# ScalarE rounds the next product's weights ahead of a block's row work, and the gate weights are asked for earlier

## The edit

ScalarE rounds one more unit, the fourth of the next product, ahead of the row work of zb and of za in each half; without it that unit's rounding stood behind the row work. SP asks for the gate weights of the second direction of each half three units earlier in its order of loads.

```diff
@@ ScalarE @@
                 for k in stream(f"zb{g}"):
                     if k in (1, 2):
                         roots(g, 1, (2 * k - 2, 2 * k - 1))
+                split_to(UNITS[f"zb{g}"][-1] + 1 + RING)
                 for j in range(4):
                     w.wait_ge(*zb_in.at(g, j))
...
             for g in range(2):
                 for k in stream(f"za{g}"):
                     pass
+                split_to(UNITS[f"za{g}"][-1] + 1 + RING)
                 for j in range(4):
                     w.wait_ge(*za_in.at(g, j))
...
@@ SP @@
-            load_to(UNITS["gb0"][0] + AHEAD + RAW)
+            load_to(UNITS["xb0"][1] + AHEAD + RAW)
             w.wait_ge(*gate_mm.at(0, 0, 1, 3))
             load_gates(0, 1)
             up_to("zb0")
             w.wait_ge(*gate_mm.at(0, 1, 1, 3))
             load_gates(1, 0)
-            load_to(UNITS["gb1"][0] + AHEAD + RAW)
+            load_to(UNITS["xb1"][1] + AHEAD + RAW)
             w.wait_ge(*gate_mm.at(1, 0, 1, 3))
             load_gates(1, 1)
```

## The program it belongs to

```python
def even_layer(x, norm_pre, norm_post, w_in, conv_w, conv_b, gate_w, gate_b, lam, sc_w, w_out):
    h = rmsnorm_2(x, norm_pre)
    proj = h @ w_in                                  # 1024 x 6144
    xa, za, xb, gb, gc, zb = split(proj)             # 1024 columns each
    ua = centred_dwconv(xa, conv_w, 2) + conv_b
    ya = rg_lru(ua, gate_w[0], ..., False) + rg_lru(ua, gate_w[1], ..., True)
    ya = ya * silu(za)
    yb = gb * centred_dwconv(gc * xb, sc_w, 1) * silu(zb)
    y = concatenate([ya, yb]) @ w_out
    return x + rmsnorm_2(y, norm_post)

def rg_lru(u, gate_w, gate_b, lam, reverse):
    r, i = sigmoid(u @ gate_w + gate_b)              # 8 heads, 128 x 128 each
    a = exp(-8 * r * softplus(-lam))
    b = sqrt(1 - a * a) * (i * u)
    return linear_scan(a, b, reverse)                # h[t] = a[t] * h[t-1] + b[t]
```

## Baseline

| | before |
|---|---|
| median of 3 runs | 1909.9 us (1908.96 to 1912.99) |
| profiled execution | 1909.39 us, span 1907.3 us |
| PE busy | 1829.6 us, 96% of the span |
| DVE, ACT, POOL busy | 42%, 39%, 41% |
| chain that ended last | PE 82%, DVE 10%, ACT 3% |
| mean granted clock | 0.986 |
| PE busy, 1350 to 1370 us | 11.81 of 20 us, clock 0.83 |
| PE busy, 1490 to 1510 us | 11.87 of 20 us, clock 0.74 |

### Its profile

One profiled execution on the slowest core, in us unless ns is written; L12 is line 12 of the kernel. 1 busy time (PEld: TensorE's weight loads), 2 busy tenths in 40 slices (PEclk: granted clock), 3 DMA queues, 4 the chain that ended last, 5 costly groups with the idle time before them and its releaser, 6 DMA issues.

```text
span 1907.3 us, 20381 instructions
## 1 busy us (share of the span) xinstructions
PE 1829.6 (96%) x8018; PEld 1440.3 (76%) x8018; DVE 799.9 (42%) x1389; ACT 749.3 (39%) x1176; POOL 777.5 (41%) x360
## 2 busy tenths in 40 slices
PE   7999999999999999899999999999899899999987
PEld 6687768888888786388888888777677688767665
DVE  3594442211221199732200211587677422245563
ACT  4523344322332366454312332444244332454432
POOL 3343214444444379634444444344444343433211
PEclk9999999999999999999999999999999899999998
DMA  5232113333233232022333332322322232322101
GB/s 184 67 99 78 56 35 93 97 98 100 88 100 99 85 103 78 0 78 88 100 100 99 100 97 91 121 69 77 109 83 73 77 100 69 108 74 66 56 22 44
DMA packets 100094, 160.31 MB, mean 84 GB/s; under 512 B 7296, under 2 KB 30208, under 8 KB 100000
## 3 DMA queue, kind: packets, MB, share of 16 engines
q1 hardware_dynamic: 100000, 159.02, 26.8%
HBM read 156.90 MB, written 2.10 MB: 83 GB/s over the span
## 4 chain that ended last, share of the span: by engine, by line
PE 82%; DVE 10%; ACT 3%; issue 3%; POOL 1%; DMA 1%; SPq 0%; POOLq 0%; DVEq 0%; ACTq 0%
PE bank L585 24%; PE bank L587 24%; PE bank L586 24%; PE bank L834 2%; PE bank L877 1%; POOL w_lo L2319 1%; DVE gla_state L2235 1%; DVE rg_t L2022 1%; DVE rg_t L2033 1%; DVE rg_i L2029 1%; DVE rg_sq L2021 1%; PE bank L665 1%; PE bank L1031 1%; PE bank L1014 1%; ACT prob L1252 1%
## 5 line engine op out<-in xcount | busy, mean ns | idle before, releaser
L2319 POOL TENSOR_TENSOR w_lo<-w_raw,w_hi 128x1024 fp32r<-128x1024 f32 (+1 forms) x286 | 690.2, 2419 | 1075.7 <-ACT w_hi L1129 1075.6
L585 PE MATMUL bank<-x_hi,w_hi 128*128 128x512 f32 (+1 forms) x1264 | 507.7, 402 | 18.1 <-POOL w_lo L2319 16.3
L1129 ACT ACTIVATE w_hi<-w_raw 128x1024 fp32r<-128x1024 f32 (+1 forms) x286 | 299.6, 1054 | 562.2 <-PE bank L587 556.5
L586 PE MATMUL bank<-x_lo,w_hi 128*128 128x512 f32 (+1 forms) x1264 | 494.9, 392 | 0.0
L587 PE MATMUL bank<-x_hi,w_lo 128*128 128x512 f32 (+1 forms) x1264 | 494.6, 391 | 0.0
L585 PEld LDWEIGHTS bank<-x_hi,w_hi 128*128 128x128 f32 (+1 forms) x1264 | 238.3, 188 | 77.8 <-POOL w_lo L2319 17.2
L586 PEld LDWEIGHTS bank<-x_lo,w_hi 128*128 128x128 f32 (+1 forms) x1264 | 238.5, 189 | 54.4 <-issue 5.1
L587 PEld LDWEIGHTS bank<-x_hi,w_lo 128*128 128x128 f32 (+1 forms) x1264 | 238.0, 188 | 52.0 <-issue 0.2
L585 PE MATMUL bank<-w_hi,f_hi 128*128 128x512 f32 x512 | 200.0, 391 | 0.0
L587 PE MATMUL bank<-w_hi,f_lo 128*128 128x512 f32 x512 | 199.3, 389 | 0.0
L586 PE MATMUL bank<-w_lo,f_hi 128*128 128x512 f32 x512 | 199.2, 389 | 0.0
(11 more groups left out here) (270 smaller groups left out, 2081.6 us busy)
## 6 DMA issues: line engine op xcount, KB each, us to landing
w_raw<-in_mlp_w SPq DMA_DIRECT2D x128, 512.0 KB, 3.7
w_raw<-in_even_w_in SPq DMA_DIRECT2D x48, 512.0 KB, 3.8
w_raw<-in_dsa_w_in SPq DMA_DIRECT2D x28, 512.0 KB, 3.6
w_raw<-in_odd_w_in SPq DMA_DIRECT2D x24, 512.0 KB, 3.6
w_raw<-in_conv_w_pw SPq DMA_DIRECT2D x32, 256.0 KB, 3.0
w_raw<-in_even_w_out SPq DMA_DIRECT2D x16, 512.0 KB, 4.2
w_raw<-in_dsa_w_out SPq DMA_DIRECT2D x8, 512.0 KB, 3.8
w_raw<-in_conv_w_pw SPq DMA_DIRECT2D x8, 512.0 KB, 3.7
```

Source lines behind the costliest of these rows:

```text
L585: e.matmul(o, sh, mh, start=first, stop=False)
L586: e.matmul(o, sh, ml, start=False, stop=False)
L1129: e.activation(hi, src, ACT.Copy).then_inc(*w_hi.up(u))
L2319: e.tensor_tensor(lo, src, hi.bitcast(F32), ALU.subtract).then_inc(*w_lo.up(u))
```

## Forecast, written ahead of the run

TensorE was taken as the bound where the change acts; 10.8 us (weights) + 2 (clock) + 2.5 (gate weights) = 15.3 us of 1909.9 gave 1894.6 us, range 1889.0 to 1901.0.

## Timing with the edit

Run time stayed within half a per cent, down by 0.30%.

| | before | changed |
|---|---|---|
| median | 1911.78 us (10 runs, 1908.96 to 1914.15) | 1906.08 us (10 runs, 1904.50 to 1908.53) |
| ratio to before | | 0.9970, 95% interval 0.9961 to 0.9980 |
| span of the profiled execution | 1907.3 us | 1906.4 us |

The change saves 5.7 us, 0.3%. I had forecast 15.3 us; the measured time lies 5 us above the upper end of my range. The median of ten runs of the kernel before is 1.9 us above the median of three from which I had started; counted from it, the forecast and its range would move up by 1.9 us, which doesn't reach 1906.08 either.

What follows compares the result with a forecast made beforehand.

Steps and rivals of the forecast that it cites:

- shorter waits for the split weights: Behind the row work, TensorE's wait shrinks from 8.2 to about 2.8 us; twice that is 10.8 us.
- gate term: Second-direction gate weights: waits of 5.4 us go, under 1 us won in first half, perhaps 2 in second; 2.5 us taken.
- two waits of 8.2 us for the weights' low halves: Between 1225 and 1540 us TensorE waits twice for GpSimd's low halves, 16.3 us together; these can be saved.
- 5.4 us of work: The unit split early gives TensorE 24 more matmuls at 0.227 us each, lasting until 1360.7.
- It costs the row work nothing: The next product's fourth unit is split inside ScalarE's 11.83 us idle time ahead of zb0's first silu, without delaying row work.
- about 1363.4 as now: When the unit after the moved one, still behind the row work, is ready: unchanged by the change.
- a way to the other side: Split before the silus holds up DVE's row chain, the wait regrows with lower clock: 1914 us; chance of slower 0.02.
- clock term: First matmuls after long waits run at a lower clock; shorter waits give back some 2 us of it.
- The split ahead of the za rows: The same split before za's rows delays a silu by a microsecond or two, TensorE three units ahead: worth nothing.
- the 20.86 us: Weights at zb0: claimed that GpSimd gets its high half 20.86 us late, before TensorE's 8.19 us wait.

## Looking back

### Why the prediction was wrong

I forecast a saving of 15.3 us as three terms: 10.8 us from shorter waits for the split weights, 2 us from TensorE's clock, 2.5 us from the earlier gate weights. The measured saving was 5.7 us. The main cause is that the moved unit of weights also moves a subtraction on GpSimd, which then runs beside DVE's chain of scans and holds it up by 2.0 us in each half; with that subtraction cut down to 8 columns the kernel took 1901.5 us instead of 1906.1, so this accounts for 4.6 (or 4.0, against the kernel before as measured beside each) of the 9.6 us that were missing. The 2.5 us of the gate term didn't come either: the same change without the earlier gate loads took 1905.6 us. The 2 to 3 us that are left aren't placed.

Step by step:

- That the kernel is bound by TensorE in this stage, and that two waits of 8.2 us for the weights' low halves are what can be saved, was right. So was the direction, and that one more unit rounded early gives TensorE 5.4 us of work.
- "It costs the row work nothing", said of rounding the unit earlier, is the step that failed. For ScalarE it holds: the split fitted into its idle time. But I followed the unit only to ScalarE and put its next unit at "about 1363.4 as now". The low half of the moved unit is GpSimd's, and from 1343.03 to 1345.96 us it ran beside a DVE addition, which took 2.70 us instead of 0.69. The row work and the next unit came 2.0 us later in each half, and the waits ended at 4.8 and 4.7 us instead of 2.8. With the subtraction cut down they were 2.8 and 2.7 us. The price could have been read before: in the kernel before, a DVE scan took 3.30 us while GpSimd subtracted and 1.22 us when it did not. The Trainium skill, in "SBUF — State Buffer", section "SBUF: two separate sides", says that a GpSimd operation, where it reads SBUF, and a DVE operation with two SBUF inputs need the same port pair, which the one that starts first holds for its whole instruction while the other waits. The trace agrees: GpSimd had started first, at 1343.03, and the same addition took 2.70 us against 0.69.
- I had named a way to the other side: a split in front of the silus that holds up DVE's row chain, up to 1914 us. DVE's chain was held up, but by GpSimd and not by ScalarE, and each of the two waits still shrank by 3.4 us, so the kernel became faster.
- The clock term was 2 us given back by shorter waits. In the profiled executions some of it came, in the second half only. The two stretches of weight products that hold the waits (1311.12 to 1383.94 and 1448.38 to 1607.34 us before, 1313.65 to 1383.11 and 1450.30 to 1604.02 us changed) became 8.6 us shorter, their waits 7.1 us, so the clock gave back about 1.5 us. In the first half the matmuls behind the wait were 0.43 us apart for 3.4 us, after 3.5 us before: a wait of half the length still cost the lower clock. In the second half it was 3.3 us after 6.1. With the subtraction cut down the two stretches (1314.32 to 1381.54 and 1448.25 to 1598.43 us) were 14.4 us shorter than before, against 12.8 us forecast for the weights and the clock together. So these two terms were sound but for GpSimd's subtraction. What came back there is not seen in the time: with the splits alone the waits shrank by 6.8 us and the time by 5.6 us.
- The gate term, 2.5 us, was wrong in size and, alone, in sign. I saw that ScalarE's sigmoids limit the third pair in the first half and left it under 1 us, which is what the pair gained (0.8 us). But I gave the second half 2 us, where the pair gained nothing, and took no account of the clock. In both halves TensorE now waits 3.75 us for the sigmoids at the third pair, and the matmuls behind that wait run at the lower clock; the work behind the gates came 0.9 us later in the first half and 2.5 us later in the second. The earlier gate weights alone made the kernel slower, 1913.3 against 1911.2 us. With the sigmoids waiting for their own tile's scan instead of the last of four, the same load order was worth 8.6 us (1893.6 against 1902.3 us), so what kept the earlier load from paying was the sigmoids' wait, the next in line.
- The split ahead of the za rows I had put at nothing. I ran no kernel with it alone. The traces agree: the only wait of TensorE for low halves behind them in the kernel before, 0.26 us at 1547.56, is gone in the changed one.
- One row I misread: the 20.86 us in front of GpSimd's subtraction are how long GpSimd had been idle, not how late its high half came. The sum doesn't use them.

What stays open: whether the earlier gate weights cost anything inside the changed kernel. Without them it took 1905.6 us, with them 1906.1, and the intervals of the two ratios overlap. Open too is what the clock takes elsewhere: after one and the same wait of 3.1 us near 1780 us it was lower in the profiled executions of all five kernels that have the moved splits and full in the two that don't, which is worth 3.0 us in one pair of executions. If the change brings this, it is part of what was missing; if not, it is chance. Either way it shows why the pair of spans differs by 0.9 us where the medians differ by 5.7.

### What to carry to other kernels

Moving a piece of work ahead moves everything that follows from it: trace the moved tile through every engine that touches it, and look at what those engines will then run beside. That one engine has an idle slot says nothing of what the next engine will hold up. And before taking a wait away, find the one that would end next at the same instruction; here the gate weights' early load made the kernel 2 us slower alone and 8.6 us faster once the sigmoids' coarse wait, on the last of four tiles, was made to fit each tile.

### What the runs showed of the hardware

- A DVE addition or multiplication of two tiles of 128x512 floats took 0.69 us alone and 2.70 to 2.88 us beside a GpSimd subtraction of 128x1024, a scan 1.22 us alone and 3.30 us beside it. GpSimd's own subtraction took 2.93 us where they met, and 2.4 us in the mean. The addition of 2.70 us ended 0.54 us behind GpSimd's instruction and the scan of 3.30 us 1.08 us behind it, each a little less than its own length, which fits waiting for GpSimd's instruction to end and not running slower beside it.
- What TensorE's clock did behind a wait differed. Behind all six waits of 3.75 to 3.77 us at the gates and all those of 4.7 to 4.8 us it fell to 1.2 GHz, in the changed kernel for 3.3 and 3.4 us behind the latter (matmuls 0.43 us apart instead of 0.23). Behind the two waits of 8.1 and 8.2 us in the kernel before that lasted 6.1 and 3.5 us. Of six waits of 2.6 to 2.9 us for the gate weights it fell behind two, and behind the same wait of 3.1 us for DVE in five of seven kernels. Removing two waits of 2.9 us altogether brought 8.6 us, though no lower clock followed them in the profiled execution with them; shortening two from 8.2 to 4.8 us brought 5.6 us, less than the 6.8 us by which they shrank.
